# The convolution's input rows moved by channel quarter, and counted in two halves

## What was changed

The 16 transfers are issued quarter by quarter (`c` outside, `i` inside) instead of phase by phase, and they raise two semaphores: `d_u0` for quarters 0 and 1, `d_u1` for quarters 2 and 3, eight each. A convolution step waits for the half that holds its quarter; whoever waited for all 16 waits for both. Four semaphores of small tables are merged into one. Sizes, number of transfers and the orders of the engines stay as they were.

```diff
-    "usp": {"d_u": 16},
+    "usp": {"d_u0": 8, "d_u1": 8},
...
+        if name in ("const", "jb", "vrs", "ebm"):
+            return "tables"
...
             def cv(g, cg):
                 oc, first = cg // 4, cg % 4 * 128
-                pe.wait_ge(*at("d_u", g, i=15))
+                pe.wait_ge(*at("d_u%d" % (cg % 4 // 2), g, i=7))
...
                 if pi == 3:
-                    dve.wait_ge(*at("d_u", g, i=15))
+                    for name in ("d_u0", "d_u1"):
+                        dve.wait_ge(*at(name, g, i=7))
...
-                for i in range(4):
-                    for c in range(4):
+                for c in range(4):
+                    for i in range(4):
                         load(out=U4[32 * i:32 * i + 32, c, :],
-                             in_=ustage[32 * c:32 * c + 32, i].rearrange("p o a -> p (o a)")).then_inc(*up("d_u", g, i=4 * i + c))
+                             in_=ustage[32 * c:32 * c + 32, i].rearrange("p o a -> p (o a)")).then_inc(*up("d_u%d" % (c // 2), g, i=c % 2 * 4 + i))
...
             def caches_to_transpose():
 
-                pool.wait_ge(*at("d_u", 0, i=15))
+                for name in ("d_u0", "d_u1"):
+                    pool.wait_ge(*at(name, 0, i=7))
```

## The computation

```python
q, k, v, u = in_proj(rms_norm(xp, g_mix_pre[l]), w_in[l])      # u = ga * sigmoid(gb), 512 channels
a = band_attn_prompt(q, k, v, att_rel_bias[l])
u_ext = jnp.pad(u, ((0, 0), (CONV_WIDTH - 1, 0), (0, 0)))
c = conv_branch(u_ext, w_dw[l], b_dw[l], conv_ln_g[l], conv_ln_b[l])
...
def conv_branch(u_ext, w_dw, b_dw, ln_g, ln_b):
    c = lax.conv_general_dilated(u_ext, w_dw[:, None, :], window_strides=(1,), padding='VALID',
        dimension_numbers=('NWC', 'WIO', 'NWC'), feature_group_count=D_CONV) + b_dw
    return jax.nn.silu(group_layer_norm(c, ln_g, ln_b))
```

## The kernel as it stood

| | before |
|---|---|
| median of 3 runs (lowest, highest) | 1245.58 us (1244.07, 1251.7) |
| the profiled execution | 1248.61 us, span 1247.3 us on core 0 |
| spans of the eight cores | 1238.6 to 1247.3 us |
| TensorE matmul busy | 1053.0 us, 84% |
| ScalarE, VectorE busy | 680.4 us (55%), 590.8 us (47%) |
| idle of TensorE before the convolution, ended by the transfer into `s_U` | 31.2 us in 4 waits: 10.4, 11.0, 9.4 and 0.4 us in groups 0 to 3 |
| share of the chain that ended last: issue of those transfers on SyncE, their landing | 4%, 2% |
| first convolution matmul of groups 0 to 3 | 100.2, 379.8, 649.1, 915.1 us |
| mean granted TensorE clock, 360 to 380 us and 640 to 660 us | 0.85 and 0.74 of full speed |

### One profiled run, no edit

One profiled execution on the slowest core, in us unless ns is written; L12 is line 12 of the kernel. 1 busy time (PEld: TensorE's weight loads), 2 busy tenths in 40 slices (PEclk: granted clock), 3 DMA queues, 4 the chain that ended last, 5 costly groups with the idle time before them and its releaser, 6 DMA issues.

```text
span 1247.3 us, 20606 instructions; the slowest of 8 cores (1238.6 to 1247.3 us)
## 1 busy us (share of the span) xinstructions
PE 1053.0 (84%) x6640; PEld 534.9 (43%) x6748; DVE 590.8 (47%) x922; ACT 680.4 (55%) x1519; POOL 101.2 (8%) x152
## 2 busy tenths in 40 slices
PE   3937855767987688999969789998999799999997
PEld 1424633333445434444436444443445444444443
DVE  2442577623445655342427766154538753263114
ACT  3532666535655746644417886265439872557333
POOL 1011000000110001001000011111000000000000
PEclk9958966888998789999989899999999999999999
DMA  9989673194799636668798979999975126339451
GB/s 184 193 104 143 108 161 94 47 203 115 155 191 218 147 104 82 156 85 131 223 154 185 251 197 206 203 264 190 309 274 210 69 95 194 135 123 281 171 169 68
DMA packets 94359, 205.44 MB, mean 165 GB/s; under 512 B 10450, under 2 KB 68736, under 8 KB 83088
## 3 DMA queue, kind: packets, MB, share of 16 engines
q0 software_dynamic: 72032, 148.04, 55.6%
q1 hardware_dynamic: 22224, 56.09, 15.4%
HBM read 211.20 MB, written 49.54 MB: 209 GB/s over the span
## 4 chain that ended last, share of the span: by engine, by line
PE 55%; DMA 14%; ACT 11%; issue 8%; DVE 7%; SPq 4%; ACTq 0%; POOL 0%; DVEq 0%; POOLq 0%
PE p_PB L865 15%; PE p_PB L1115 12%; PE p_PA L871 10%; PE p_PA L865 7%; DMA s_ring<-w_in 4%; DMA s_ring<-wup 4%; SPq L1855 4%; PE p_PA L1115 2%; DMA s_U<-s_mixT 2%; PE p_PA L1022 2%; ACT s_P L1270 2%; PE p_PA L985 2%; DMA copies<-s_ring 2%; PE p_PT L928 2%; PE p_PB L871 1%
## 5 line engine op out<-in xcount | busy, mean ns | idle before, releaser
L865 PE MATMUL p_PB<-s_hnB,s_ring 128*128 128x512 bf16 (+1 forms) x1058 | 239.8, 377 | 7.3 <-DMA s_ring<-wup 3.1
L1115 PE MATMUL p_PB<-s_ring,s_hid 128*128 128x512 bf16 x873 | 203.6, 384 | 6.5 <-ACT s_hid L1405 3.4
L865 PEld LDWEIGHTS p_PB<-s_hnB,s_ring 128*128 128x128 bf16 x1088 | 105.6, 99 | 122.6 <-issue 11.6
L865 PE MATMUL p_PA<-s_UV,s_ring 128*128 128x512 bf16 x624 | 145.7, 392 | 5.1 <-DVE s_UV L1490 1.9
L1403 ACT ACTIVATE s_tCB<-p_PB 128x512 f32<-128x512 f32 (+1 forms) x160 | 82.2, 514 | 109.6 <-PE p_PB L865 105.4
L1762 DVE TENSOR_TENSOR s_acc<-s_acc,p_PB 128x512 f32<-128x512 f32 x84 | 56.6, 684 | 166.4 <-PE p_PB L1115 166.1
L1115 PEld LDWEIGHTS p_PB<-s_ring,s_hid 128*128 128x128 bf16 x896 | 86.8, 99 | 107.9 <-issue 10.6
L871 PE MATMUL p_PA<-s_ring,s_mixT 128*128 128x512 bf16 x498 | 117.5, 389 | 4.5 <-DVE s_xt L1743 2.1
L865 PEld LDWEIGHTS p_PA<-s_UV,s_ring 128*128 128x128 bf16 x640 | 63.7, 100 | 82.8 <-issue 13.1
L985 PE MATMUL p_PA<-s_UV,s_KR 128*128 128x256 bf16 x320 | 62.2, 294 | 34.8 <-ACT s_P L1267 16.7
L1405 ACT ACTIVATE s_hid<-s_tCB 128x512 bf16<-128x512 f32 x128 | 80.6, 630 | 12.0 <-ACT s_tCB L1403 0.4
(11 more groups left out here) (245 smaller groups left out, 1420.0 us busy)
## 6 DMA issues: line engine op xcount, KB each, us to landing
s_ring<-copies POOLq DMA_DIRECT2D x60, 1024.0 KB, 7.8
copies<-s_ring POOLq DMA_DIRECT2D x27, 1024.0 KB, 15.3
s_ring<-wup POOLq DMA_DIRECT2D x16, 1024.0 KB, 16.3
s_ring<-wdn POOLq DMA_DIRECT2D x16, 1024.0 KB, 17.5
s_ring<-w_in POOLq DMA_DIRECT2D x10, 1024.0 KB, 16.1
s_xt<-xh SPq DMA_DIRECT2D x16, 512.0 KB, 8.6
y<-s_acc SPq DMA_DIRECT2D x14, 512.0 KB, 7.0
s_gbc<-gpost SPq DMA_DIRECT2D x12, 512.0 KB, 10.9
```

The costliest lines, as they stand in the source:

```text
L865: m = mm(out[:, 0:n], lhsT=w[:, kc, oc * 128:(oc + 1) * 128], rhs=src[:, kc, c0:c0 + n], start=(kc == 0), stop=(kc == 7))
L1115: m = mm(out[0:r, :], lhsT=hidden(g)[:, (8 * c + kc) % 12, ti * 128:ti * 128 + r], rhs=w[:, kc, :], start=(kc == 0 and (c == 0 or not whol ...
```

## Expected

TensorE was taken to bound the kernel, idle 31.2 us before first convolution steps. Gains of 4.3 + 4.6 + 5.5 + 0.4 = 14.8 us, less about 2 for group 0, gave 1232.5 us, range 1224 to 1242.

## Timing with the edit

Change in run time: -1.0%.

The kernel took 1234.77 us (median of 7 runs, 1231.98 at the lowest) beside 1245.42 us for the kernel before on the same chip. Its ratio to the kernel before is 0.9899, with a 95% interval from 0.988 to 0.9917: about 1% faster, some 12.6 us by the ratio. In a later job the same kernel was 0.9911 (0.9881 to 0.9942) of the kernel before. Two of the seven runs took 1338.15 and 1377.29 us with one die at a lower clock; the medians hold such runs and every ratio leaves them out.

A forecast was written before the change was run, and what follows sets the result against it.

The forecast's parts named there:

- Group 0, 4.3 us less a deduction of 2: Before group 0's first convolution step: step 2 moves from 104.40 to about 100.1 at best, 4.3 us, less about 2.
- The deduction: Group 0: about 2 us off, as GpSimd awaits all 16 transfers before issuing cache and weight loads, which a gain may meet.
- Landing times: Transfers into `s_U`: 5 to 6 us of landing; the eighth issued 5.1 us ahead lets group 0's step 0 start 5.1 earlier.
- Group 1, 4.6 us: Before group 1's convolution: eighth transfer 5.9 us ahead, but step 2 moves only from 384.48 to about 379.9, 4.6 us.
- Group 2, 5.5 us: Before group 2's convolution: eighth transfer 5.5 us ahead, step 1 follows only at 660 us, so 5.5 us stay.
- The clock: Around the gaps: shorter gaps may let the granted clock, 0.74 of full speed around group 2's gap, fall less; no size.
- Slab building and exponentials behind the gap: Work behind the gap that starts from TensorE's results and should move with it; no size given.
- The rival on the other side: `s_U` transfers: four in a row from the same 32 partitions land more slowly, about 1262 us; slower by over 1%: 0.04.

## Looking back

### Why the prediction was right

The forecast was 1232.5 us within 1224 to 1242, and the kernel took 1234.77. The main cause of the 1% is the one that was forecast: TensorE stands idle for less time in front of the first convolution step of groups 0, 1 and 2, since that step waits for eight transfers and not for sixteen. Idle time fell from 10.7, 10.0 and 6.8 us to 8.2, 5.4 and 1.0 us (means of the eight cores). With every step made to wait for both halves again, and the rest of the change left in, the kernel was 1.0032 of the kernel before (interval 1.0003 to 1.0061), and with the new order of the transfers alone 0.9996 (0.9977 to 1.0015), so that nothing else in the change gains. The half waits alone are worth about 1.2% by these ratios (0.9911 in the second measurement over 1.0032, an estimate across two chips), a little more than the whole change. The sum came out nearly right, but several of its terms did not.

- **Group 0, 4.3 us less a deduction of 2.** The forecast held that the third convolution step (step 2, the first that needs the second half) could move up by 4.3 us. That failed: the row at 104.40 us was taken for step 2, and it is step 3. Step 2 started at 102.30 us in the kernel before, and it cannot start before the last landing near 100, which leaves about 2 us. It moved by 1.9 us on core 0, and the mean gap got 2.5 us shorter. The deduction rested on weight and cache loads that would be late; on none of the eight cores of the changed kernel did such a load end an idle time of TensorE between 84 and 135 us. Two errors cancelled.
- **Landing times.** The forecast gave the eighth transfer the landing time of the sixteenth, 5 to 6 us after the issue. In the changed kernel the first half was complete 6.3, 7.6 and 6.1 us after the issue of the eighth in groups 0, 1 and 2 (means of the cores); the sixteenth of the kernel before had landed after 5.3, 5.7 and 6.0 us. Time to landing, min/median/max over the seventh and eighth transfer and then over the fifteenth and sixteenth, group 1 of the kernel before, core 0:

```profile
DMA to landing us min/median/max: 6.6/6.7/6.8
...
DMA to landing us min/median/max: 5.3/5.5/5.7
```

  The seventh and eighth of group 1 in the changed kernel, core 4, and the chain of waits behind them:

```profile
DMA to landing us min/median/max: 6.7/7.3/7.9
```

```profile
364.80 7.92 DMA s_U<-s_mixT
372.71 0.24 issue
372.96 1.12 PE p_PA L1024 x9
```

  Where one semaphore counts all sixteen, the profile can only pair landings with issues in their order, so the landing of an eighth transfer is certain only in the changed kernel, where it ends a count. There it stands apart from the seventh (7.9 against 6.7 us); in the kernel before it does not (6.6 and 6.8). The trace of before thus understates what a wait for the first eight costs.

- **Group 1, 4.6 us.** The mean gap got 4.6 us shorter, but what held it there was mostly the late landing of the eighth transfer, 7.92 us after its issue, and not the second half, as was forecast: on five of the eight cores step 2 waited for nothing further. That the size came out is luck.
- **Group 2, 5.5 us.** Here the second convolution step follows 9 to 11 us after the first, so that nothing takes the gain back. The gap got 5.8 us shorter on the mean. The clock, which the forecast named without a size, was worth another 2.3 us: the step and the eight matmuls behind it took 1.12 and 3.62 us behind a gap of 9.42 us, and 0.66 and 1.89 us without it. With the half wait in group 2 alone the gap was 2.94 us on core 0, and the two rows took 0.66 and 1.89 us as well.
- **What the sum left out.** "Slab building and exponentials behind the gap" should have moved with it, and the two counts and the merged table semaphores stood at nothing. Between the first step of group 1 and the transfers of group 2, 2.4 us of the lead were lost: that stretch took 245.7 us on the mean before and 248.1 after. In another pair of runs it was 242.7 us with the new order of the transfers alone and 248.4 with the whole change. The earlier start of the convolution is not what loses them: with two counts of eight, the merged semaphores and no step waiting by half the stretch took 249.1 us, with half waits in group 0, 1 or 2 alone 247.9, 246.3 and 247.4. All six kernels with two counts lie above both that have one count of 16. Part of the loss is an idle time inside a convolution step, between two of its matmuls, that no release ends in the trace; before (core 0) and after (core 4):

```profile
406.87 0.40 PE L1022 MATMUL p_PA<-s_slab,s_U 128*128 128x128 bf16 x4 [2.35 <-issue]
```

```profile
401.45 0.45 PE L1024 MATMUL p_PA<-s_slab,s_U 128*128 128x128 bf16 x5 [3.18 <-issue]
```

  With no half wait at all, core 0 has such a stop a few matmuls earlier in the order, before work on `p_PB`:

```profile
403.00 0.27 PE L867 MATMUL p_PB<-s_W1s,s_ring 128*128 128x16 bf16 x5 [3.94 <-issue]
```

  All idle time in the stretch that the profile puts down to issue is 1.6 us before and 1.1 with the new order alone (means of the cores), and 2.6 to 3.9 us in the six kernels with two counts. The traces point to the loading of TensorE's instructions. In the stop of the kernel before that is shown above (404.5 to 406.9 us), one packet of 16 KB of the kind "instruction" was moved from 404.5 to 405.4 us; the queues between 404.4 and 405.4 us (packets, MB, share of the 16 engines):

```profile
q1 hardware_dynamic: 54, 0.21, 72.1%
q0 software_dynamic: 29, 0.07, 32.0%
q8 instruction: 1, 0.02, 5.5%
```

  Each of the 65 stops of over 0.5 us that no release ends between 390 and 420 us, over all cores of all eight traces, ends 0.6 to 1.7 us behind the end of such a packet on that queue. No run changed the instructions' loading by itself, so this is argued and not shown, and why two counts make the stop longer stays open, as does the rest of the loss.
- **The rival on the other side**, slower landings because four transfers in a row leave the same partitions, did not happen: with the new order alone the time was 0.9996 of the kernel before, and the sixteenth landed 5.8, 5.9 and 6.0 us after its issue in groups 0 to 2, where it had taken 5.3, 5.7 and 6.0.

Put together, on the means of the cores: 2.4 + 5.0 - 2.4 + 5.7 + 2.3 + 0.3 + 0.5 - 0.5 = 13.3 us of span, where 0.3 is group 3, 0.5 comes behind it, and the -0.5 is a later start of the first transfers. The forecast had 14.8 - 2 = 12.8. It came near by luck: the missed clock and the missed loss before group 2 are of the same size, and so are the two errors in group 0.

### What to carry to other kernels

A step that waits for a whole batch of transfers, issued one behind another, can wait for the part that it reads; what that is worth ends at the next step that needs the rest, so that the gain is read from the distance in time between those two steps, and each row must be matched to its step by counting. Do not give the first part of a batch the landing time of the last transfer: here it was complete up to 1.9 us later than that, and a trace in which one semaphore counts the whole batch does not show it. A change of semaphores alone can move time elsewhere, so it wants a kernel of its own in which nothing else differs. A gap that gets short enough can be worth more than its length, as the clock behind it stays up (group 2 here); one that only gets shorter, as in group 1, is not.

### What was not expected of the hardware

- Sixteen equal transfers of 34 KB, mostly 0.63 us apart, did not land after equal times: in group 0 of the kernel before the first took 8.1 us and the last 5.1 (core 0); in the changed kernel 7.8 and 5.9, and the eighth 6.7 (core 4). The order can turn round: in group 1 after, the first took 5.5 us, the eighth 7.9 and the last 6.9. The software-driven queue used 91.3% of the DMA engines' time around the transfers of group 1 (355 to 380 us, after, core 4), beside 20.7% for the queue of these transfers.

  The Trainium skill ("DMA: Bandwidth & Descriptors", Queues, rings and completion order) says that each DMA engine takes turns between the queues that have work for it, a packet at a time. Landings of 5 to 8 us beside a busy queue fit that; no run here took the other queue's work away.
- Halving a gap from 10.0 to 5.4 us (group 1) gave no clock back, cutting one from 6.8 to 1.0 us (group 2) did. Single first steps took 1.12 us behind idle times of 5.04 us and more, and on core 3 of the changed kernel in group 1 behind 3.21 us as well; one behind 2.94 us, with the half wait in group 2 alone, took 0.66.
- TensorE stopped for 0.3 to 4.4 us with no release to end it, at about the same place (between 397 and 410 us) on every core before and after, in the middle of a run of nine matmuls. Stops of over 0.5 us ended 0.6 to 1.7 us behind the end of a 16 KB packet of the instruction queue.
